# Five norms' sums of squares added up on Pool instead of the vector engine

**Trace summary.** The page is one execution under the profiler, slowest core; times in us unless marked ns, Lnnn a source line. Parts: engine busy times, 40 slices in busy tenths (PEclk is TensorE's granted clock), DMA queues, the critical chain, the costliest instruction groups (busy, mean ns, idle before and its releaser), DMA issues. The chain is left out here.

```text
span 2224.3 us, 27339 instructions
## 1 busy us (share of the span) xinstructions
PE 2081.4 (94%) x10625; PEld 1009.8 (45%) x10625; DVE 1208.7 (54%) x2186; ACT 808.3 (36%) x1481; POOL 38.3 (2%) x40
## 2 busy tenths in 40 slices
PE   6989999999999988979899999979989997999996
PEld 2444644444444433435344444436446653444442
DVE  4876644546554347665566633266765536765332
ACT  3347633323332222435333322134367743322220
POOL 0100000000000002000000000000000000000000
PEclk9989999999999989989999999987989998999998
DMA  5310023323333303320223332225300011433310
GB/s 182 111 51 1 1 76 104 102 72 112 104 104 123 96 29 121 97 76 11 66 81 112 101 123 89 100 69 180 95 1 1 1 41 36 127 105 109 114 57 38
DMA packets 52184, 179.18 MB, mean 81 GB/s; under 512 B 5984, under 2 KB 9696, under 8 KB 51680
## 3 DMA queue, kind: packets, MB, share of 16 engines
q1 hardware_dynamic: 52064, 177.51, 25.7%
HBM read 174.34 MB, written 2.10 MB: 79 GB/s over the span
## 5 line engine op out<-in xcount | busy, mean ns | idle before, releaser
L1496 DVE SCALAR_TENSOR_TENSOR w_lo<-w_raw,w_hi 128x1024 f16<-128x1024 f32 x317 | 382.1, 1223 | 238.4 <-ACT w_hi L1164 238.1
L815 PE MATMUL pS<-xx,w_hi 128*128 128x512 f16 x1264 | 484.8, 384 | 19.3 <-DVE tmp L1551 14.3
L816 PE MATMUL pS<-xx,w_hi 128*128 128x512 f16 x1264 | 484.5, 383 | 0.0
L817 PE MATMUL pS<-xx,w_lo 128*128 128x512 f16 x1264 | 484.0, 383 | 0.0
L815 PE MATMUL pS<-arena,w_hi 128*128 128x512 f16 x924 | 350.7, 380 | 1.4 <-DVE arena L1511 1.4
L816 PE MATMUL pS<-arena,w_hi 128*128 128x512 f16 x924 | 350.5, 379 | 0.0
L817 PE MATMUL pS<-arena,w_lo 128*128 128x512 f16 x924 | 350.5, 379 | 0.0
L1164 ACT ACTIVATE w_hi<-w_raw 128x1024 f16<-128x1024 f32 x317 | 322.9, 1042 | 21.6 <-PE pS L838 20.9
L1173 ACT ACTIVATE arena<-src 128x512 f16<-128x512 f32 x106 | 66.7, 629 | 378.4 <-DVE src L2061 202.4
L815 PEld LDWEIGHTS pS<-xx,w_hi 128*128 128x128 f16 x1264 | 124.7, 99 | 171.7 <-DVE tmp L1551 18.3
L817 PEld LDWEIGHTS pS<-xx,w_lo 128*128 128x128 f16 x1264 | 124.7, 99 | 153.0 <-issue 6.7
(11 more groups left out here) (297 smaller groups left out, 2326.7 us busy)
## 6 DMA issues: line engine op xcount, KB each, us to landing
w_raw<-in_w SPq DMA_DIRECT2D x317, 512.0 KB, 3.6
X<-in_x SPq DMA_DIRECT2D x1, 2112.0 KB, 8.1
arena<-in_c SPq DMA_DIRECT2D x2, 1024.0 KB, 6.7
out_t<-X SPq DMA_DIRECT2D x8, 256.0 KB, 2.0
arena<-in_h SPq DMA_DIRECT2D x4, 256.0 KB, 14.7
arena<-in_h SPq DMA_DIRECT2D x2, 512.0 KB, 9.1
arena<-in_c SPq DMA_DIRECT2D x2, 256.0 KB, 4.0
arena<-arena SPq DMA_DIRECT2D x4, 128.0 KB, 2.6
```

The source lines that it names most:

```text
L815: pe.matmul(ps, wh, ah, start=f, stop=False)
L816: pe.matmul(ps, wh, al, start=False, stop=False)
L817: mm = pe.matmul(ps, wl, ah, start=False, stop=l)
L1496: dve.scalar_tensor_tensor(out=w_lo[:, u % WR, :], in0=w_raw[:, u % RAW, :], scalar=WS, in1=w_hi[:, u % WR, :], op0=ALU.mult, op1=ALU.subt ...
```

**Timings so far.**

| what | value |
|---|---|
| median of three runs | 2227.48 us (2225.87 to 2229.28) |
| profiled execution | 2226.09 us, span 2224.3 us |
| PE busy | 2081.4 us (94%) |
| DVE (vector engine) busy | 1208.7 us (54%) |
| ACT (ScalarE) busy | 808.3 us (36%) |
| POOL busy | 38.3 us (2%), 40 instructions |
| mean granted TensorE clock | 0.958 |
| DVE adds `acc<-acc,sq` (L1521) | 83, median 684 ns |
| DVE copies `acc<-sq` (L1518) | 13, median 419 ns |

**Task.**

```python
def rms_norm(x, g):
    xf = x.astype(jnp.float32)
    y = xf * lax.rsqrt(jnp.mean(xf * xf, axis=-1, keepdims=True) + EPS)
    return (y * g.astype(jnp.float32)).astype(x.dtype)
...
    h = h + swiglu(rms_norm(h, norm_ffn[layer]), ...)          # x1
...
    h = rms_norm_2(x, norm_mix_pre[layer])                     # xb, p2
    m = mixer_a(h, ...)   # or mixer_c
    x = x + rms_norm_2(m, norm_mix_post[layer])
    h = rms_norm_2(x, norm_mlp_pre[layer])                     # p1, p3
    x = x + rms_norm_2(sq_relu_mlp(h, ...), norm_mlp_post[layer])
```

**Patch.** For `x1`, `xb`, `p1`, `p2` and `p3` the vector engine no longer adds the squares. Pool copies the first square into `acc` and adds the other seven, each behind the square's semaphore and its own previous sum, and then makes the norm's power as before. The other norms keep their sums on the vector engine.

```diff
+            def add_squares(name):
+
+                for k in range(KD):
+                    q = PL.q[name] + k
+                    pool.wait_ge(squared, q + 1)
+                    if k == 0:
+                        pool.tensor_copy(acc[:, 0:T], sq[:, q % 2, 0:T]).then_inc(sq_summed, 1)
+                    else:
+                        pool.wait_ge(sq_summed, q)
+                        pool.tensor_tensor(acc[:, 0:T], acc[:, 0:T], sq[:, q % 2, 0:T], ALU.add).then_inc(sq_summed, 1)
+                norm_power(name)
...
-            norm_power("x1")
+            add_squares("x1")
             norm_power("x2")
-            norm_power("xb")
+            add_squares("xb")
...
-            norm_power("p1")
+            add_squares("p1")
             norm_power("mb")
-            norm_power("p2")
+            add_squares("p2")
             norm_power("mc")
-            norm_power("p3")
+            add_squares("p3")
...
                 if n:
-                    add_square("x1", n - 1)
                     lo(PL.r["x1"] + n - 1, ...)
...
                     lo(PL.r["xb"] + n - 1, ...)
-                    add_square("xb", n - 1)
...
                         lo(PL.r[next_] + n - 1, ...)
-                        add_square(next_, n - 1)
```

**Estimate beforehand.** TensorE was taken to bound the kernel; nearly 3 us in each of p1, p2 and p3 made about 8 us, lowered to 7, so 2234 us against 2227 if nothing changed, 8 times in 10 between 2226 and 2243.

**Effect.** About level: a run takes 0.31% more time than it did.

The changed kernel takes 2235.06 us (median of 9 runs, 2232.55 to 2236.30) against 2227.48 us before: a ratio of 1.0031 with a 95% interval of 1.0021 to 1.0040, 7.6 us slower. The profiled execution's span is 2231.8 us, 7.5 us longer.

A forecast was written before the change was run, and what follows sets the result against it.

The forecast's parts named there:

- Pool's adds and the vector engine's operations take turns: In the norms' slices: the engines block each other, so each slice pays Pool's add; slower by over 0.2%: 0.57.
- Fills that held up four scalings behind norm xb: Behind xb four small scalings took 5.64 us while Pool filled memory, 0.87 in p1; blocking was therefore expected here.
- Taking them off the vector engine gains nothing by itself.: In p1 the vector engine's adds lie off TensorE's path, 2.2 us to spare, so removing them gains nothing.
- Pool's add about 1.3 us.: Wide Pool add, in no row: bounded between 0.68 and 2.43 us, estimated near the lower end.
- Pool's longer adds and copy delay the norm's sum by 5.0 us: In each of p1, p2, p3: 0.65 us more in each of seven adds, about 0.4 for the copy.
- less the 2.2 to spare it is nearly 3 us on TensorE's path: In p1 the last add ended 2.2 us before TensorE's sum; subtracted from 5.0, nearly 3 us per norm.
- x1 and xb cost nothing.: Nothing counted: xb's loop has one vector operation fewer, and in x1 the matmuls leave far more room.
- The total.: About 8 us over p1, p2 and p3, lowered to 7 because part of the adds may slip into gaps.

**Why the prediction came out as it did.**

The change moved the adding of squares for five norms from the vector engine to Pool. The prediction said 2234 us (2226 to 2243); it is 2235.06, 0.31% slower than before.

**The main cause is that Pool's adds and the vector engine's operations take turns.** Both read memory, and one holds the other up for its whole length: where Pool's add of 1.27 us and the vector engine's sum into `X` began together, the sum took 1.81 us instead of 0.69. In p1, p2 and p3 the loop over the slices went from 2.65 us a slice to as much as 3.17, while TensorE needs 2.59. TensorE's lead starts 0.44 us late and then waits for low parts. From the preceding norm's power instruction to that of p1, p2 and p3 the program takes 1.93, 2.13 and 2.05 us longer, 6.1 of the 7.5 us between the two profiled executions, and late starts and waits account for 5.4 of them. With Pool's adds replaced by fills, which only write, the same sum took 0.69 us beside a fill of 1.44, and TensorE waited in no lead; with adds of half the width (0.72 us) the sum took 1.27. These two kernels keep the late start, by Pool's first copy, and still took 2233.36 and 2233.87 us; with the copy and the adds both cut to one column the whole cost was gone. The Trainium skill (SBUF — State Buffer, "Who interferes with whom") states that a vector instruction with two inputs in SBUF contends with a Pool instruction that reads SBUF, not with one that only writes; these rows agree.

*Fills that held up four scalings behind norm xb, as a sign that Pool's adds would block too.* The conclusion came out, but those rows show another pair: a fill against scalings with one tensor input (5.64 us instead of 0.87). Against a two-input sum a fill blocked nothing, as the 0.69 us above show.

*"Taking them off the vector engine gains nothing by itself."* Borne out: with copy and adds cut to one column, so that nobody did the work, the kernel took 2226.70 us, a ratio of 0.9999 to before.

*Pool's add about 1.3 us.* It took 1.27, 1.86 times the vector engine's 0.684. The Trainium skill (GPSIMD Engine Reference, "Performance versus the Vector engine") gives 1.96 for an add of 2048 columns; for 512 the row decides.

*Pool's longer adds and copy delay the norm's sum by 5.0 us; "less the 2.2 to spare it is nearly 3 us on TensorE's path", for p1, p2 and p3.* This is the step that failed, in its path and in its size. The 2.2 us were measured at the norm's sum, and TensorE never waited there: Pool's last add in p1 ended 1.5 us before it was asked for. The low parts came late first, since each passes behind a vector operation that Pool has held up. The prediction counted all delays into one sum at the end; the trace has them as a late start (0.44 us in each norm, from Pool's first copy, which lies on the first low part: 1.19 us instead of 0.75) and as idle times of 0.29 to 0.41 us ahead of later ones. Measured against matmuls that begin 0.215 us apart without a wait, these delays add up to 1.6 us in p1, 1.7 in p2 and 0.75 in p3, with the start 2.1, 2.1 and 1.2 us instead of nearly 3. In p3 another 0.85 us went to four more matmuls at the lower clock, and while TensorE was slower it waited less.

*x1 and xb cost nothing.* Borne out: with only these two on Pool the kernel took 2227.36 us, ratio 0.9999.

*The total.* 7 us had been taken from 8 by a guess that some adds slip into gaps; in p1 to p3 nearly every add met a vector operation. That 7.6 was met is partly luck, as the halves show. With the wide adds alone (the first copy cut to one column) the kernel took 0.38% more than before, with the wide copy alone (the adds cut to one column) 0.27%, with both 0.31%: they don't add up. The copy alone delays TensorE by 1.3 us and cost 6.0 (4.0 to 8.0), and a delay of the same size made without Pool, by a fill on the vector engine, cost 3.8 us (1.8 to 5.8).

The prediction had no term for what comes on top, TensorE's clock. After an idle time some matmuls run at the lower of two levels, 0.43 us apart instead of 0.215, and how many differs. Of what the profiled executions add from the norm ahead of p1 on, 4.8 of 6.6 us with the copy alone and 3.9 of 5.4 with the delay without Pool are in TensorE instructions that follow one another without idle time. The mean granted clock of the timed runs fell from 0.957 to 0.954 and 0.955. In the change itself only 0.5 of 6.9 us are of this kind, and its mean clock is 0.956, so there the direct delays are nearly the whole. Why the change, which has the same late starts and waits besides, lost less at the lower level than the copy alone stays open; single executions of one kernel differ by about 2 us as well. A kernel in which Pool adds without blocking the vector engine was not tried.

**What to carry to other kernels.**

Before work is moved to Pool "beside" the vector engine, look at what both read: two-input vector operations and a Pool operation that reads memory came one after the other here (0.69 us became 1.81 beside an add of 1.27), so Pool's longer instruction is added to the vector engine's loop. A Pool fill left such an operation alone, but held up scalings with one tensor input (5.64 us instead of 0.87), so look at the pair and not at Pool alone. Check the next consumer's pace (here 2.59 us a slice against 2.65): a loop that just keeps up has no room, and an engine that isn't the bottleneck on average can be one there. And look at the first slice separately, since a small delay ahead of TensorE's restart was not hidden by anything behind it: 0.45 us in each of three leads cost 3.8.

**What the runs showed of the hardware.**

A late start of TensorE cost more than its length: 0.45 us in each of three leads cost 3.8 us (1.8 to 5.8) in a kernel without any use of Pool there. Behind a restart, TensorE's first matmul after an idle time, 6 to 9 matmuls ran at the lower level of the clock in some stretches and 12 to 14 in others, 0.21 us lost with each, and where the long stretches fell changed with the delay. The Trainium skill (TensorE: Matmul & The Clock Gate, "What's actually happening") states that this number differs between runs of the same kernel. The runs here bear that out in part: 19 timed runs of the kernel before list granted clocks from 0.953 to 0.959, with times from 2230.7 to 2225.1 us. But of four kernels with the same late start and no waits the wide copy alone and the adds of half the width had the same pattern to 0.03 us in every stretch from norm to norm, and the fills and the delay without Pool shared another to 0.08 us in all but the last. In that last stretch, behind p3, the delay without Pool and the kernel with only x1 and xb on Pool, in which p3 was as before, both lost 1.9 us in their profiled executions, the latter with 14 slow matmuls instead of 7.

The price of holding up goes both ways and is not shared out: in some slices a two-input vector operation that began within 0.01 us of Pool's add kept its 0.69 us, and Pool's add took 1.82 instead of 1.27; in others the add kept its 1.27, and the vector operation took 1.81.
